# Down projection of fifteen experts by seven block products placed between the next expert's columns

## The diff under test

For experts 0 to 14 the down projection (256 x 1024 by 1024 x 1024) is cut into 2 x 2 blocks, and the output blocks are formed from seven block products instead of eight (the Strassen-Winograd scheme). A block product is 128 tokens by 512 hidden values by 512 outputs: 12 matmuls of 512 columns. The products need sums of blocks on both sides:

- The sums of the weights (t1 to t4) are formed in the raw buffer: ScalarE writes the negative of one block over another, and GpSimd's queue issues a 1 MB transfer that reads the other block again from HBM and adds it on. Each operand is split in two parts, fourteen in all, in a ring of three.
- The sums of the hidden values are formed by four subtractions and additions of VectorE for each of the last four rows.
- Three products are evicted by ScalarE and three added by VectorE; the products 3 to 6 accumulate onto what lies in PSUM.

The products of an expert no longer stand between its own columns but behind columns 0, 1, 3, 5, 6, 7 and 8 of the next expert (`BEHIND`), and its scatter follows the last of them. The last expert keeps its eight rows, behind its columns 11 to 15 and after them. Its loads of `xacc` start after the scatter of expert 14, which now is issued inside the last expert; the final normalisation goes in batches of 4, 4, 4 and 5 tiles behind columns 12 to 15 and after the last one. The weights of prompt tokens are applied in two steps, and buffers are placed anew. The diff, cut to its core:

```diff
-STREAM = ["g0", "u0"] + sum([[f"g{f}", f"u{f}", f"d{f - 1}"] for f in range(1, KT)], []) + [f"d{KT - 1}"]
+STREAM = [f"{n}{f}" for f in range(KT) for n in "gu"]
 NS = len(STREAM)
-LEAD = 2
-RINGS = {"gu": 4, "d": 4}
-STAGES = {"gu": 4, "d": KT}
...
+HALF = KT // 2
+OPERANDS = ["b11", "b21", "t1", "t2", "t3", "t4", "b22"]
+PARTS = [f"{name}{i}" for name in OPERANDS for i in range(2)]
+BEHIND = {0: 0, 1: 1, 3: 2, 5: 3, 6: 4, 7: 5, 8: 6}
+SPLIT_AT = {1: [3], 2: [4, 5], 4: [6, 7], 5: [8], 6: [9, 10], 7: [11, 12], 8: [13]}
+SPLIT_NEXT = {13: 0, 14: 1, 15: 2}
+D_FIRST = (1, 6, 7, 8)
 
...
+        DOWN_AT = {11: 0, 12: 1, 13: 2, 14: 3, 15: 4}
...
+        def quarter(name):
+
+            low, right = name in ("b21", "t2", "b22"), name in ("t3", "b22")
+            return raw_d[:, HALF * low:HALF * low + HALF, 512 * right:512 * right + 512]
+
+        def part_of(e, n):
+
+            return quarter(OPERANDS[n // 2])[:, n % 2 * 2:n % 2 * 2 + 2, :]
+
...
+        def splits(e, i):
+
+            more, d = [], []
+            if e * NS + i + LEAD < NE * NS:
+                more = [("gu", *divmod(e * NS + i + LEAD, NS))]
+            if e:
+                d = [("d", e - 1, n) for n in SPLIT_AT.get(i, ())]
+            if i in SPLIT_NEXT and e < LAST:
+                d.append(("d", e, SPLIT_NEXT[i]))
+            if i >= 9 and e == LAST:
+                d.append(("row", e, i - 9))
+            return d + more if i in D_FIRST else more + d
 
...
+                def block_product(e, j):
+
+                    to = pd[:, (0, 1, 2, 0, 0, 0, 2)[j], :]
+                    onto = j > 2
+                    if j == 0:
+                        pe.wait_ge(VG.sem, VG.at(e, f"l{HALF - 1}"))
+                        pe.wait_ge(VD.sem, VD.at(e - 1, "c21"))
+                    elif j == 1:
+                        pe.wait_ge(VG.sem, VG.at(e, f"l{KT - 1}"))
+                        pe.wait_ge(VD.sem, VD.at(e - 1, "p2"))
+                    elif j == 2:
+                        pe.wait_ge(VD.sem, VD.at(e - 1, "p3"))
+                    elif j < 6:
+                        pe.wait_ge(AY.sem, AY.at(e, ("p1", "u2", "u3")[j - 3]))
+                    else:
+                        pe.wait_ge(VD.sem, VD.at(e, "p5"))
+                    for i in range(2):
+                        n = 2 * j + i
+                        w = ring_d(e, n)
+                        pe.wait_ge(VP.sem, VP.at(e, PARTS[n]))
+                        for q in (2 * i, 2 * i + 1):
+                            high, low = hh[:, q, j, :], hl[:, q, j, :]
+                            right = slice(512 * (q % 2), 512 * (q % 2) + 512)
+                            pe.matmul(to, high, dh[:, w, right], start=not onto and q == 0, stop=False, skip_group_check=onto)
+                            pe.matmul(to, high, dl[:, w, right], start=False, stop=False, skip_group_check=onto)
+                            mm = pe.matmul(to, low, dh[:, w, right], start=False, stop=q == HALF - 1, skip_group_check=onto)
+                        mm.then_inc(*DP.inc(PARTS[n]))
+
+                def down(f):
+                    w = ring_d(LAST, f)
                     first, last = f == 0, f == KT - 1
-                    if f < KT - 2:
-                        pe.wait_ge(VW.sem, VW.at(e, f"d{f}"))
...
+                    for i in range(NS):
+                        f = i // 2
+                        if i % 2 == 0:
+                            pe.wait_ge(AG.sem, AG.at(e, f"g{f - 1}") if f else AG.at(e - 1, f"g{KT - 1}"))
+                            column(e, h, i, pg)
+                            if one and f >= KT // 2:
+                                turn_next(e + 1, f - KT // 2)
+                        else:
+                            hid_done(pe, *((e, f"c{f - 1}") if f else (e - 1, f"c{KT - 1}")))
+                            column(e, h, i, pu)
+                        if e == 0 and i == 1:
                             index(1)
-                        if 0 < f < KT - 1:
-                            down(e, f - 1)
-                    down_context(e, one)
+                        if e and i in BEHIND:
+                            block_product(e - 1, BEHIND[i])
+                        if final(e) and i in DOWN_AT:
+                            down(DOWN_AT[i])
                     if two:
                         pe.wait_ge(VX.sem, VX.at(e + 1, f"x{TURNS - 1}"))
                         index(e + 2)
-                    for f in (KT - 2, KT - 1):
-                        down(e, f)
+                    if final(e):
+                        down(KT - 3)
+                    down_context(e, one)
+                    if final(e):
+                        for f in (KT - 2, KT - 1):
+                            down(f)
 
                 experts(pe, body)
 
...
+                def negated(e, name):
+
+                    if name == "t1":
+                        for f in range(HALF):
+                            act.wait_ge(dld[f // 2], 32 * (e + 1))
+                        act.wait_ge(PC.sem, PC.at(e, "context"))
+                        act.wait_ge(VP.sem, VP.at(e, "b111"))
+                        src = quarter("b11")
+                    elif name == "t2":
+                        act.wait_ge(added["t1"], 16 * (e + 1))
+                        act.wait_ge(VP.sem, VP.at(e, "b211"))
+                        src = quarter("t1")
+                    elif name == "t3":
+                        act.wait_ge(PC.sem, PC.at(e, "context"))
+                        src = quarter("t3")
+                    else:
+                        act.wait_ge(added["t2"], 16 * (e + 1))
+                        act.wait_ge(VP.sem, VP.at(e, "t11"))
+                        src = quarter("t2")
+                    act.activation(quarter(name), src, ACT.Copy, scale=-1.0).then_inc(*AN.inc(name))
+
+                def copied(e, j, name):
+
+                    to = {"p1": ye[:, 0, 0:512], "u2": ye[:, 0, 512:DM], "u3": ye[:, 1, 512:DM]}[name]
+                    act.wait_ge(DP.sem, DP.at(e, PARTS[2 * j + 1]))
+                    act.wait_ge(CP.sem, CP.at(e - 1, "added"))
+                    act.activation(to, pd[:, 0, :], ACT.Copy).then_inc(*AY.inc(name))
 
                 def turned(e, h, j):
...
+                def summed(e, c, j, name, done):
+
+                    to = {"c11": ye[:, 0, 0:512], "c22": ye[:, 1, 512:DM], "c12": ye[:, 0, 512:DM]}[done]
+                    v.wait_ge(DP.sem, DP.at(e, PARTS[2 * j + 1]))
+                    v.wait_ge(AY.sem, AY.at(e, name))
+                    v.tensor_tensor(to, pd[:, 1 if done == "c11" else 2, :], to, ALU.add).then_inc(*VD.inc(c))
+                    v.wait_ge(VD.sem, VD.at(e, c))
+                    gated(e, to, to, done)
+
+                def gated(e, to, src, done):
+
+                    g, c = int(done[1]) - 1, int(done[2]) - 1
+                    v.scalar_tensor_tensor(to, src, vals[:, e % 3, g:g + 1], gate2[:, 512 * c:512 * c + 512], ALU.mult, ALU.mult)\
+                     .then_inc(*VD.inc(done))
+
+                def evicted(e, i):
+
+                    if i == 3:
+                        summed(e, "p2", 1, "p1", "c11")
+                    if i == 7:
+                        summed(e, "p5", 4, "u3", "c22")
+                    if i == 8:
+                        v.wait_ge(DP.sem, DP.at(e, "t41"))
+                        v.wait_ge(CP.sem, CP.at(e - 1, "added"))
+                        gated(e, ye[:, 1, 0:512], pd[:, 0, :], "c21")
+                    if i == 9:
+                        summed(e, "p3", 6, "u2", "c12")
+
+                def hidden(e, f):
+
...
+                    if f < HALF or final(e):
+                        return
+                    q = f - HALF
+                    done = lambda name: v.wait_ge(VG.sem, VG.at(e, f"{name}{f}"))
+                    v.tensor_tensor(sums[:, 3, :], full[:, q, 0, :], full[:, q, 1, :], ALU.subtract).then_inc(*VG.inc(f"x{f}"))
+                    done("m")
+                    v.tensor_tensor(sums[:, 1, :], full[:, q, 1, :], sums[:, 4, :], ALU.add).then_inc(*VG.inc(f"z{f}"))
+                    done("z")
+                    v.tensor_tensor(sums[:, 2, :], sums[:, 1, :], full[:, q, 0, :], ALU.subtract).then_inc(*VG.inc(f"y{f}"))
+                    done("y")
+                    v.tensor_tensor(sums[:, 5, :], sums[:, 0, :], sums[:, 2, :], ALU.subtract).then_inc(*VG.inc(f"w{f}"))
+
...
+                def block_sum(e, name):
+
+                    low, right = ADDEND[name]
+                    at = e * NR + NS + HALF * low
+                    g.wait_ge(AN.sem, AN.at(e, name))
+                    g.dma_start(quarter(name), d["w_stream"][at:at + HALF, :, 512 * right:512 * right + 512].rearrange("f p c -> p f c"),
+                                accum_op=ALU.add).then_inc(added[name], 16)
...
+                def scatter(e):
+                    h, k = e % 2, e // 2
+                    g.wait_ge(AC.sem, AC.at(e, "c"))
+                    g.wait_ge(VD.sem, VD.at(e, "c12"))
```

(104 more changed lines are left out.)

447 lines of the change are left out of this document (249 added, 198 removed).

## The computation

```python
def ec_moe(h, p):
    B, L, D = h.shape
    T = B * L
    xt = h.reshape(T, D)
    aff = jax.nn.softmax((xt @ p["w_router"]).astype(F32), axis=-1)
    cap = (EC_CAPACITY_FACTOR * T) // N_EXPERTS
    vals, idx = lax.top_k(aff.T, cap)
    xs = xt[idx]
    hid = jax.nn.silu(jnp.einsum("ecd,edf->ecf", xs, p["w_e_gate"])) * jnp.einsum("ecd,edf->ecf", xs, p["w_e_up"])
    ye = jnp.einsum("ecf,efd->ecd", hid, p["w_e_down"]) * vals[..., None].astype(h.dtype)
    y = jnp.zeros((T, D), h.dtype).at[idx.reshape(-1)].add(ye.reshape(-1, D))
    return y.reshape(B, L, D)
```

## Baseline

| what | value |
| --- | --- |
| median of 3 runs | 3275.08 us (3274.41 to 3278.94) |
| the profiled execution: its own time, its span | 3273.48 us, 3271.6 us |
| PE busy | 3085.6 us, 94% |
| DVE busy | 1911.9 us, 58% |
| ACT busy | 1413.3 us, 43% |
| POOL busy | 526.9 us, 16% |
| columns (128x272, three groups of 2048 matmuls) | 596.2, 591.4 and 589.6 us |
| down rows (128x512, three groups of 512 matmuls) | 204.0, 203.8 and 202.5 us |

### Its profile

The page is one execution under the profiler, slowest core; times in us unless marked ns, Lnnn a source line. Parts: engine busy times, 40 slices in busy tenths (PEclk is TensorE's granted clock), DMA queues, the critical chain, the costliest instruction groups (busy, mean ns, idle before and its releaser), DMA issues. The chain is left out here.

```text
span 3271.6 us, 52938 instructions
## 1 busy us (share of the span) xinstructions
PE 3085.6 (94%) x20253; PEld 2673.1 (82%) x20253; DVE 1911.9 (58%) x3135; ACT 1413.3 (43%) x2101; POOL 526.9 (16%) x440
## 2 busy tenths in 40 slices
PE   7899999899979879999999984999999999999997
PEld 2378888798945779999997764999999999899996
DVE  5544443433345578776755558666666666666656
ACT  4633333422244145564644541444444444444446
POOL 1011111000023334101000003121111111112212
PEclk9999999999989889999999996999999999999998
DMA  8733332421199976767656443565655555565668
GB/s 329 264 113 114 126 106 90 153 60 60 57 313 361 362 241 219 232 218 229 216 171 202 155 149 131 197 204 193 199 195 192 193 185 183 183 208 195 198 205 311
DMA packets 334757, 630.73 MB, mean 193 GB/s; under 512 B 28408, under 2 KB 209912, under 8 KB 329865
## 3 DMA queue, kind: packets, MB, share of 16 engines
q1 hardware_dynamic: 308575, 568.47, 50.7%
q0 software_dynamic: 16992, 54.88, 5.6%
q10 hardware_dynamic: 8976, 4.46, 0.5%
HBM read 490.16 MB, written 137.56 MB: 192 GB/s over the span
## 5 line engine op out<-in xcount | busy, mean ns | idle before, releaser
L71 PE MATMUL experts_bank<-experts_xT_high,experts_w_high_gu 128*128 128x272 f32 x2048 | 596.2, 291 | 6.4 <-DVE experts_w_low_gu L3375 3.9
L73 PE MATMUL experts_bank<-experts_xT_high,experts_w_low_gu 128*128 128x272 f32 x2048 | 591.4, 289 | 0.0
L72 PE MATMUL experts_bank<-experts_xT_low,experts_w_high_gu 128*128 128x272 f32 x2048 | 589.6, 288 | 0.0
L71 PEld LDWEIGHTS experts_bank<-experts_xT_high,experts_w_high_gu 128*128 128x128 f32 x2048 | 386.1, 189 | 12.8 <-ACT experts_act_g L3198 5.3
L72 PEld LDWEIGHTS experts_bank<-experts_xT_low,experts_w_high_gu 128*128 128x128 f32 x2048 | 387.1, 189 | 4.6
L73 PEld LDWEIGHTS experts_bank<-experts_xT_high,experts_w_low_gu 128*128 128x128 f32 x2048 | 386.0, 188 | 0.0
L3375 DVE TENSOR_TENSOR experts_w_low_gu<-experts_w_raw_gu,experts_w_high_gu 128x1024 fp32r<-128x1024 f32 x256 | 302.6, 1219 | 25.3 <-ACT experts_w_high_gu L3151 20.5
L2146 PE MATMUL merge_bank<-merge_rows_high,merge_w_gates_high 128*128 128x272 f32 x896 | 261.4, 292 | 9.1 <-DVE merge_rows_low L2303 5.9
L3151 ACT ACTIVATE experts_w_high_gu<-experts_w_raw_gu 128x1024 fp32r<-128x1024 f32 x256 | 256.8, 1045 | 14.0 <-DMA experts_w_raw_gu<-in_w_stream 14.0
L2148 PE MATMUL merge_bank<-merge_rows_high,merge_w_gates_low 128*128 128x272 f32 x896 | 260.6, 291 | 0.0
L2147 PE MATMUL merge_bank<-merge_rows_low,merge_w_gates_high 128*128 128x272 f32 x896 | 259.2, 289 | 0.0
(11 more groups left out here) (435 smaller groups left out, 7256.4 us busy)
## 6 DMA issues: line engine op xcount, KB each, us to landing
experts_w_raw_gu<-in_w_stream SPq DMA_DIRECT2D x256, 512.0 KB, 4.6
experts_w_raw_d<-in_w_stream SPq DMA_DIRECT2D x128, 512.0 KB, 6.7
merge_rows_b<-scratch_hT SPq DMA_DIRECT2D x52, 544.0 KB, 5.4
filters_wm<-in_w_mod SPq DMA_DIRECT2D x12, 2048.0 KB, 11.2
merge_rows_t<-scratch_row_sums SPq DMA_DIRECT2D x36, 544.0 KB, 6.7
merge_y<-scratch_yhy SPq DMA_DIRECT2D x32, 544.0 KB, 5.1
merge_y<-scratch_yret SPq DMA_DIRECT2D x32, 544.0 KB, 4.7
x_early<-in_xT SPq DMA_DIRECT2D x17, 512.0 KB, 5.2
```

What stands on the lines that cost most here:

```text
L71: pe.matmul(out, lhs[0], rhs[0], start=start, stop=False)
L72: pe.matmul(out, lhs[0], rhs[1], start=False, stop=False)
L73: return pe.matmul(out, lhs[1], rhs[0], start=False, stop=stop)
```

## Measured

Change in run time: +5.4%.

The changed kernel takes 3453.85 us (median of 4 runs, 3450.49 to 3457.81), against 3274.76 us before: 1.0544 times the time, 95% interval 1.0526 to 1.0563, or 179 us more. It was forecast to take 3245 us.

What follows compares the result with a forecast made beforehand. TensorE was taken to bound the stage: 3275 us less 42 for dropped matmuls, plus 7 for waits on block sums and 5 at the end, gives 3245 us, range 3222 to 3274.

Steps and rivals of the forecast that it cites:

- TensorE bounds the stage and loses 180 matmuls, 42 us: Down projection: 12 fewer matmuls in each of 15 experts, 0.23 us each, take away about 42 us on the full TensorE.
- the block sums cost 0.5 us of waiting per expert, 7 us in all: First block sum has 16 us for negation, 1 MB adding transfer and two splits; waits about 0.5 us per expert, 7 us.
- VectorE would go to about 0.8 of the stage and stay off the path: Six more operand splits (about 7 us) and 8 us of sums per expert raise VectorE from about 0.62 to 0.8.
- the later row loads cost 5 us net at the end: Last expert's row loads start after expert 14's scatter: 47 us of transfers against some 30 us of TensorE work, 5 us net.
- The way to slower that was named: Each adding transfer lands 4 us late, 15 experts lose 60 us, time 3305 us; chance of slower 0.13.

## Looking back

### Why the prediction was wrong

**The main cause.** The four weight sums of each expert hold TensorE: the adding transfers cost 103 us (3453.85 us with them, 3350.5 without, 3351.2 when each moves 256 KB instead of 1 MB), and taking out ScalarE's negations as well, from which they start, gave another 69 us (3281.3 without both). Together that is 172 of the 179 us over the kernel before. Neither fills an engine. Both are steps of a chain that TensorE has to wait for. The 69 us come only where VectorE's token count, which finds out the tokens of the expert two further on, stands ahead of the splits that the negations delay: in expert 14, which makes no such count, the negations cost 0.4 us, in the thirteen before it 5.2 us each. Against the forecast of 3245 us the miss is 209 us; 36 us of it remain without the sums.

**That TensorE bounds the stage and loses 180 matmuls, 42 us: right as a term.** It issued 20073 matmuls instead of 20253, still 0.23 us apart where nothing was late. But 42 us is what TensorE would win if it stayed full, and it did not: 80.00 busy us of 80 became 69.75.

**That the block sums cost 0.5 us of waiting per expert, 7 us in all: this is the step that failed.** It compared one sum with the time until the product that needs it: 16 us for a negation, a transfer and two splits. An expert in the middle took 87.3 us against 73.5 us of matmul time, so 13.8 us per expert; 11.2 us of them went with the sums. Even the first sum did not keep the 16 us: in one middle expert it took 22.6 us from the end of the context product (2690.07) to the start of the product that needs it (2712.70), because ScalarE began the negation 4.9 us late and put the second negation ahead of the first sum's splits. Three things were left out of the step:

- The sums are a chain. The second is made from the first and the fourth from the second, each a negation of 1.9 us and a landing of 10.1 to 10.7 us, one after another, while columns and products of 3 us each go by.
- ScalarE works in program order, so a wait for a landing holds everything behind it. The 4.75 us wait ahead of product 4 was for a copy out of PSUM that had nothing to do with the transfer. Moving just one split behind that copy won only 11 us, because product 4 then waited for its own operand, whose transfer took 12.0 us.
- The order of work on ScalarE and VectorE was not priced. ScalarE is busy for only 57% of a middle window, but the first negation delays the split which product 1 needs at once, and VectorE then does six operations of the token count (2.1 us) ahead of its part. Product 1 lost 2.1 to 3.0 us in each of experts 1 to 13, and 0.3 us or less in the last two, where the negation stays but no token count is made.

The landing itself was not priced too low: the scatter that it was read from took 15.1 us, the transfers a median of 11.1 us. It was used once where three stand in a row. The Trainium skill's page "DMA: Bandwidth & Descriptors", section "Anatomy of one DMA — SWDGE (gpsimd) path", fits a transfer from GpSimd's queue as about 2.0 us plus its bytes at 436 GB/s, by estimate 4.4 us for 1 MB and 2.6 us for 256 KB. The runs differ: 11.1 and 4.1 us for transfers that add, with the DMA engines 0.75 and 0.63 busy in a middle window; the measurement decides. A landing as short as that estimate for 1 MB was seen only with 256 KB, and there the transfers cost nothing.

**That VectorE would go to about 0.8 of the stage and stay off the path: right in the work, wrong in what it means.** Its work per middle expert rose from 47.9 to 63.4 us, where some 15 us more were forecast; the share came to 0.73 (58.77 of 80 us) only because an expert takes longer. But it was on the path, as product 1 shows. A share says what an engine could still take, not that its next instruction is ready in time. At other times VectorE was idle, 196.2 us in all ahead of splits of the column weights, because ScalarE was late.

**The clock was not in the sum.** In one middle expert TensorE ran at the lower of its two levels (1.2 instead of 2.4 GHz) behind the wait inside product 1 and the one ahead of product 4: 0.23 us instead of 0.125 for 15 matmuls of a column, 0.43 instead of 0.23 for nearly all of product 4. That is 1.5 and 2.4 us in that expert, beside losses of 2.0 and 4.9 us to the waits. Elsewhere it fell at other places: matmuls at the lower clock followed product 1 in only four of experts 1 to 13. The granted clock, 1.00 in the middle windows of the stage before, was 0.94 to 0.98 in most of them after.

**That the later row loads cost 5 us net at the end: too much, and in the wrong place.** From the activation that opens the last expert on ScalarE to the end, the kernel before took 104.0 us, the changed one 136.7 us, and the changed one without transfers 123.7 us. Of the 32.7 us more, 19.3 us are the 84 matmuls of the seven products that moved into it and 13 us again the transfers; that leaves at most 0.4 us for the row loads.

**The way to slower that was named, 4 us of lateness per expert and 3305 us,** was the right kind and too small: it thought of one lateness per expert, not of three landings in a row, of a clock that can fall behind a wait, and of the negations. And the transfers did not land late for their kind, 11.1 us against the scatter's 15.1; they were issued late, one behind another.

**What stays open.** Without the sums 2.6 us per expert are still lost in the mean (3.4 us in the one taken apart), most of it ahead of the token count's matmuls, where TensorE waits for VectorE's split of the next expert's tokens. They eat nearly all of the 2.8 us that the product left out saves. What placing that work earlier would give was not tried. Nor was the token count moved behind the splits while the negations stay, so that it takes both to cost the 69 us rests on the last experts alone.

### What to carry to other kernels

When TensorE is full and work is moved to engines with room, price the chain and not the share: follow each new operand from the event that allows it to the matmul that needs it, with each landing at the duration that the same kind of transfer has in the trace, and count how many such steps stand in a row. An engine that takes a wait in program order delays everything behind it, and work for a later expert that stands ahead of an urgent split delays that split. Putting one eviction ahead of such a wait won only 11 us here, and making the transfers short won 103 us; starting them a stage earlier is what this suggests, and it was not tried. And a wait on TensorE can cost more than itself, since the matmuls behind it may run at the lower clock.

### What the runs showed of the hardware

A transfer that adds onto SBUF held the DMA engines about twice as long for its bytes as the plain weight loads. The software queue moved 62.9 MB more than in the run without the transfers (117.80 against 54.88 MB) and its share of the sixteen engines rose from 5.8% of 3350.2 us to 15.9% of 3448.7 us, 354 us or 5.6 us a MB; the plain loads and stores of the first queue took 49.2% of 3350.2 us for 568.07 MB, 2.9 us a MB. Where that queue carries weight loads alone (2106 to 3180 us of the run with a quarter of the bytes) it is 2.8 us a MB, 43.4% of 1074 us for 165.62 MB. With a quarter of the bytes the adding transfers take 6.0 us a MB (8.6% of 3352.3 us less the same 194 us, for 15.7 MB more). The Trainium skill's page "Collectives: The Full Stack", section "The bandwidth ceiling: the fold count and why AG ≠ RS ≠ AR", puts the half rate of a collective that adds (ReduceScatter, against AllGather) down to the add's two source reads. The ratio here, 1.9 to 2.1, would fit that for a kernel's own transfer; the reads themselves were not seen apart.
